# Scale and shift rows of two LayerNorms: loaded as 4 KB rows and spread by GpSimd

## What was changed

Each vector is loaded once, into partition 0 of the tile, 4 KB. GpSimd waits for both rows of a norm and copies each of them to all 128 partitions with `partition_broadcast`. ScalarE (first norm) and VectorE (second norm) now wait for GpSimd's semaphore instead of the DMA's. The spread of the first norm stands in GpSimd's order ahead of its two subtractions for the rounded rest of the normalised rows, the second after its last `affine`.

```diff
@@ SyncE
             load_part(sp, 3)
-            sp.dma_start(ln1p[:, 0, :], a["ln1_g"][0].partition_broadcast(P)).then_inc(s_lnp, 16)
-            sp.dma_start(ln1p[:, 1, :], a["ln1_b"][0].partition_broadcast(P)).then_inc(s_lnp, 16)
+            for i, name in enumerate(("ln1_g", "ln1_b")):
+                sp.dma_start(ln1p[0:1, i, :], a[name][0:1]).then_inc(s_lrow, 16)
             sp.wait_ge(s_ohalf, 1)
...
             sp.wait_ge(s_acc, TB)
-            sp.dma_start(ln1p[:, 0, :], a["ln2_g"][0].partition_broadcast(P)).then_inc(s_lnp, 16)
-            sp.dma_start(ln1p[:, 1, :], a["ln2_b"][0].partition_broadcast(P)).then_inc(s_lnp, 16)
+            for i, name in enumerate(("ln2_g", "ln2_b")):
+                sp.dma_start(ln1p[0:1, i, :], a[name][0:1]).then_inc(s_lrow, 16)
@@ GpSimd
+            def spread(n):
+
+                pool.wait_ge(s_lrow, 32 * n)
+                link(pool.partition_broadcast(ln1p[:, 0, :], ln1p[0:1, 0, :]))
+                pool.partition_broadcast(ln1p[:, 1, :], ln1p[0:1, 1, :]).then_inc(s_lspr, 1)
+
+            spread(1)
             for t in range(TB):
                 pool.wait_ge(s_h1hi, t + 1)
...
             for t in range(TB):
                 pool.wait_ge(s_z1, 2 * t + 2)
                 affine(t, acc, ln1p, s_acc)
+            spread(2)
@@ ScalarE
-            act.wait_ge(s_lnp, 64)
+            act.wait_ge(s_lspr, 1)
             act.activation(lflat, lflat, ACT.Copy, scale=ALPHA).then_inc(s_lnA, 1)
@@ VectorE
             dve.wait_ge(m_acc, pairs * 4 + 2)
-            dve.wait_ge(s_lnp, 96)
+            dve.wait_ge(s_lspr, 2)
             for i in range(4):
                 dve.wait_ge(m_c, pairs * 4 + i + 1)
                 merged(i).then_inc(s_accd, 1)
```

More of the change, by code:

```diff
@@ L267, in hybrid_trunk_kernel @@
         s_lnp = sem("ln_params_loaded")
+        s_lrow = sem("output_ln_rows_loaded")
+        s_lspr = sem("output_ln_rows_spread")
         s_brlo = sem("branch_split")
```

## What the kernel has to compute

```python
h = layer_norm(x, ln_in_g, ln_in_b)
# combined projection, four mixers (pooling, forgetting attention,
# indexer-selected sparse attention, convolution), gated merge
up = jnp.einsum('bsnc,ncd->bsnd', branches, w_branch[l])
g = jax.nn.sigmoid(gate.reshape(B, S, N_BRANCH, D) + b_gate[l].reshape(N_BRANCH, D))
mixed = jnp.sum(g * up, axis=2) @ w_out[l]
h = layer_norm(DEEPNORM_ALPHA * h + mixed, ln1_g[l], ln1_b[l])
# 4 groups of 4 experts: the best group, then its best two; experts are 1024 -> 512 -> 1024
moe = hier_moe(h, router_g[l], router_g_b[l], router_e[l], router_e_b[l],
               expert_w_gate[l], expert_w_up[l], expert_w_down[l])
h = layer_norm(DEEPNORM_ALPHA * h + moe, ln2_g[l], ln2_b[l])
```

## The kernel as it stood

| what | us |
|---|---|
| median of 3 runs | 465.68 (465.43 to 467.22) |
| the profiled execution's own time | 464.87 |
| its span in the profile | 463.1 |
| TensorE matmul busy | 442.0 (95%) |
| VectorE busy | 251.3 (54%) |
| ScalarE busy | 173.3 (37%) |
| GpSimd busy | 63.4 (14%) |
| DMA, mean over the span | 304 GB/s, 140.96 MB |

### Profiler output for the unedited kernel

One profiled execution on the slowest core, in us unless ns is written; L12 is line 12 of the kernel. 1 busy time (PEld: TensorE's weight loads), 2 busy tenths in 40 slices (PEclk: granted clock), 3 DMA queues, 4 the chain that ended last, 5 costly groups with the idle time before them and its releaser, 6 DMA issues.

```text
span 463.1 us, 6957 instructions
## 1 busy us (share of the span) xinstructions
PE 442.0 (95%) x2770; PEld 304.5 (66%) x2770; DVE 251.3 (54%) x518; ACT 173.3 (37%) x280; POOL 63.4 (14%) x71
## 2 busy tenths in 40 slices
PE   6999999999999999999989999999999999999890
PEld 6889999999999999998844434443444435442230
DVE  5079959989987776996771413231421413231147
ACT  4176476445575677262662101111132101111035
POOL 8974920000000000000135300000000000000000
PEclk9999999999999999999999999999999999999996
DMA  8993534533555544999869999999999999999952
GB/s 250 306 329 116 183 128 147 181 129 147 181 183 183 183 147 150 402 420 356 359 263 374 405 425 419 421 423 418 422 421 422 420 418 425 422 419 423 420 246 91
DMA packets 39216, 140.96 MB, mean 304 GB/s; under 512 B 6745, under 2 KB 10994, under 8 KB 26897
## 3 DMA queue, kind: packets, MB, share of 16 engines
q1 hardware_dynamic: 37856, 138.72, 77.0%
q10 hardware_dynamic: 752, 1.58, 1.0%
q0 software_dynamic: 576, 0.23, 0.3%
HBM read 139.47 MB, written 1.05 MB: 303 GB/s over the span
## 4 chain that ended last, share of the span: by engine, by line
PE 82%; DMA 8%; SPq 5%; DVE 2%; ACT 1%; issue 1%; DVEq 0%; ACTq 0%
PE bank L1142 20%; PE bank L1420 18%; PE bank L1444 10%; PE bank L1052 6%; DMA ring<-in_expert_w_down_dram 6%; PE bank L1282 5%; SPq L472 5%; PE bank L1023 4%; PE bank L1271 4%; PE bank L1357 3%; PE bank L1367 2%; DMA ring<-in_w_in_dram 2%; PE bank L1263 1%; PE bank L1065 1%; PE bank L1077 1%; PE bank L1174 1%
## 5 line engine op out<-in xcount | busy, mean ns | idle before, releaser
L1420 PE MATMUL bank<-ring,gates 128*64 128x512 f32 x512 | 113.5, 594 | 3.9 <-DMA ring<-in_expert_w_up_dram 2.4
L1142 PE MATMUL bank<-rounded 128*128 128x256 f32 x768 | 95.0, 284 | 0.0
L1142 PEld LDWEIGHTS bank<-rounded 128*128 128x128 f32 x768 | 92.8, 192 | 0.8 <-issue 0.7
L1420 PEld LDWEIGHTS bank<-ring,gates 128*64 128x64 f32 x512 | 35.9, 137 | 72.8 <-issue 66.7
L1444 PE MATMUL bank<-ring,gates 128*64 128x512 f32 x256 | 57.8, 597 | 0.1
L1589 DVE TENSOR_TENSOR rounded<-ring,rounded 128x1024 fp32r<-128x1024 f32 x32 | 37.0, 1217 | 9.3 <-ACT rounded L732 9.3
L1444 PEld LDWEIGHTS bank<-ring,gates 128*64 128x64 f32 x256 | 17.2, 136 | 33.6 <-issue 29.9
L2014 DVE TENSOR_TENSOR rounded<-bank,rounded 128x512 fp32r<-128x512 f32 x16 | 11.1, 691 | 45.6 <-ACT rounded L952 36.4
L732 ACT ACTIVATE rounded<-ring 128x1024 fp32r<-128x1024 f32 x32 | 31.2, 1056 | 4.1 <-PE bank L1052 4.1
L2002 DVE SCALAR_TENSOR_TENSOR gates<-gates,bank 128x512 f32<-128x512 f32 x8 | 6.0, 748 | 48.9 <-PE bank L1420 48.9
L1052 PE MATMUL bank<-rounded 128*128 128x256 f32 x240 | 29.6, 284 | 0.0
(11 more groups left out here) (287 smaller groups left out, 587.5 us busy)
## 6 DMA issues: line engine op xcount, KB each, us to landing
ring<-in_expert_w_gate_dram SPq DMA_DIRECT2D x32, 1024.0 KB, 18.0
ring<-in_expert_w_up_dram SPq DMA_DIRECT2D x32, 1024.0 KB, 18.5
ring<-in_expert_w_down_dram SPq DMA_DIRECT2D x32, 1024.0 KB, 19.8
ring<-in_w_in_dram SPq DMA_DIRECT2D x10, 2048.0 KB, 7.9
ring<-in_w_branch_dram SPq DMA_DIRECT2D x2, 2048.0 KB, 8.0
ring<-in_w_out_dram SPq DMA_DIRECT2D x2, 2048.0 KB, 10.4
ring<-in_w_in_dram SPq DMA_DIRECT2D x3, 1024.0 KB, 14.8
ring<-in_w_in_dram SPq DMA_DIRECT2D x1, 1280.0 KB, 9.4
```

What stands on the lines that cost most here:

```text
L1142: last = pe.matmul(bank[:, b, c * T:(c + 1) * T], w[wpart][:, k, at:at + P], hT_part[hpart][:, k, :], start=(k == 0 and hpart == wpart), s ...
L1420: done = pe.matmul(bank[CAP * e:CAP * e + CAP, part % 2, :], xg[:, FC * h + k, c:c + CAP], w[:, e, k * HALF:(k + 1) * HALF], start=(h == 0 ...
```

## Measured

The edit cost 2.1% of the run time.

The changed kernel takes 475.90 us (median of 4 runs, 474.99 to 476.41) against 465.56 us: 1.0207 times the kernel before, 95% interval 1.0177 to 1.0236. That is 10.3 us slower, where 0.5 us was forecast. The profiled execution took 476.0 us and has a span of 474.3 us, 11.2 us more than the profiled execution before; the medians differ by 10.3 us.

The account below looks back on a forecast made before the run. The prediction held that the old row loads end last at neither place, with the last expert weights releasing TensorE at 445.81 us. It summed 465.7 + 0.5 delay - 0 gain = 466.2 us, range 464.6 to 471.0.

Parts of the forecast that it names:

- GpSimd, idle otherwise, spreads them: First norm's rows: GpSimd copies the small rows in two 2.36 us passes, 4.7 us, which was said to fit.
- The forecast's strongest rival: Second norm, tail: each spread costs two passes, ending at 455.4, merges 4.3 us late, 470.0 us; chance four in ten.
- The 3.4 us to spare for ScalarE at the first norm: First norm: ScalarE scales the rows, then idles 3.36 us until TensorE releases it at 223.81, leaving room for the spread.
- Tail: Second norm's rows: land near 446, spread by about 450.7, with waits around 451.3; VectorE's merges need them from 451.17.
- The forecast 0.5 us of delay: Second norm, tail: spread rows ready around 451.3 for merges at 451.17, taken as 0.5 us added to the time.
- No gain from 2 MB less DMA: Both places: removed loads count 0; a gain over 0.5% needs weights 2.3 us earlier; faster given 0.06.

Follow-up runs that it names:

- experiment 7: Changed kernel, with the spread's routine set, left by the previous execution, named for building the identity matrix; ordinary set fetched only before the first iota: 472.47 us, ratio 1.0136.

## Afterwards

### Why the prediction was wrong

The main cause: what the spreads leave in GpSimd at the end of an execution makes it stand still at the start of the next. In the changed kernel MODIFY_POOL_CONFIG records stand ahead of both spreads (72.1 and 269.3 us) and at the subtractions between them (227.1 us), and where a fetch ended GpSimd's idle time last in the runs here, that time was 5.5 to 13.2 us. The last record in an execution is the one ahead of the second spread. The first stands at the first select, which builds the identity matrix that TensorE needs first: PE's first matmul, at 13.20 us, is released by it. In the profile GpSimd stands still from 1.40 to 12.86 us where the kernel before went on after 0.24 us. Adding only "load the ordinary set" at the very end of the changed kernel brought it to 465.82 us, ratio 1.001 (0.9984 to 1.0035) to the kernel before; adding only "load the other set" at the end of the kernel before made that one 475.67 us, with no spread in it. So the measured loss of 10.3 us comes from what is left behind. Any effect of the spreads and the loads themselves lies within that interval, -0.7 to +1.6 us.

How 11.5 us of standing still become 11.1 us in the profiled executions (476.0 against 464.87 us), by the start times of the same work in the two profiles:

| work | before | after | later by |
|---|---|---|---|
| GpSimd's select for the identity matrix | 1.39 | 12.86 | 11.47 |
| first matmuls of the input projection | 12.29 | 21.11 | 8.82 |
| w_out matmuls | 204.26 | 214.50 | 10.24 |
| matmuls that wait for the router's choice | 233.76 | 244.01 | 10.25 |
| first matmuls with expert weights | 238.29 | 249.05 | 10.76 |
| last down weights used | 445.81 | 456.90 | 11.09 |

In the kernel before, TensorE had also waited behind the identity for normalised rows and for its weights (0.88, 0.55 and 1.17 us); in the kernel after these were there by then, which hides 2.65 us. Then 1.42 us are lost again: GpSimd's normalisation passes are late too, and stretch one more of VectorE's 1.21 us passes to 3.37 us, with TensorE waiting behind. Another 0.51 us arises ahead of the first expert matmuls. These are the pieces of the chain of work that ended last there (start us, us, what), after and then before:

```profile
244.86 0.43 PE bank L1358 x2
245.29 0.93 PE bank L994 x4
246.22 2.80 PE bank L1367 x16
```

```profile
234.64 0.77 DVE rounded L1905 x2
235.46 1.23 PE bank L1357 x8
236.71 1.03 ACT gates L928 x2
237.74 0.55 issue
```

TensorE had idled 1.5 us just before these in both kernels (until 244.01 and 233.76). In the kernel after its granted clock then was 0.50 of full speed from 245.3 to 246.2 us and 0.66 from there to 249.05, in the kernel before 1.00 throughout. The slow matmuls before 246.22 cost the 0.5 us; the 16 behind them took 2.80 us, but from their start to the first expert matmul is 2.83 us in both kernels, since the kernel before had to wait for ScalarE there. The change is not the cause of this dip: it also shows with the ordinary set loaded back at the end (16 matmuls in 3.33 us, at a clock of 0.57), which is not slower than the kernel before, and in the kernel before itself with four fetches put in that start only later (3.59 us, at 0.53). What makes it come and go stayed open. The last 0.33 us arise between 373 us of the profile after, where the shift is still 10.75 us, and the last weights. The kernel's own time moves with the clock as well: 25 executions of the kernel before ran from 463.88 us at a mean granted clock of 0.993 to 467.67 us at 0.987.

Point by point:

- "GpSimd, idle otherwise, spreads them", costed as passes alone. This is the step that failed. The prediction took the copying to all partitions as two 2.36 us passes of an idle engine and put the start of the kernel at nothing. The passes' own duration was even priced too high (1.3 to 2.0 us was measured in the changed kernel). Left out were the fetches around a spread (11.2 us of idle time between the first spreads and the subtractions), and that what an execution ends with shows at the start of the next. In its place the runs showed GpSimd idle for 11.7 us ahead of the identity matrix, and for 12.1 us in a kernel with no spread.
- The forecast's strongest rival, at 470.0 us with four chances in ten, allowed for a one-time cost, but "in the tail". No run shows one there: the fetch ahead of the second spread did not lengthen the tail, for GpSimd reached that point 186 us before the rows landed, and the two spreads then took 1.30 us each. The cost came at the other end of the program, which the diff doesn't touch and where nothing looked related. The traces give the fetches a length, 5.5 and 5.9 us for the set of `partition_broadcast` in a calm stretch, 7.7 and 8.5 us for the ordinary set there, up to 13.2 us beside traffic; and the record MODIFY_POOL_CONFIG shows where they stand.
- The 3.4 us to spare for ScalarE at the first norm: right, it still idles 3.4 us there. What the prediction overlooked is tighter: GpSimd's subtractions, 11.2 us after the spread, stand behind the fetch of the ordinary set. In the changed kernel that just fits, for ScalarE released them last; in two other runs this fetch ended last and took 10.6 and 11.3 us. The profiles name no instruction that waited for the subtractions themselves, but where they began late they met short VectorE instructions of the routing and stretched them (0.16 to 1.40 us with only the first norm spread, 0.33 to 1.55 us with its spreads doubled), and the routing's matmuls came 1.1 and 1.2 us later. In the measured times, ratios 1.0016 and 1.0026 to the kernel before, neither is clearly there.
- Tail: right, and better than forecast. It put the landed rows near the last weights and the spreads' end near the merges. The rows landed by 455.29 us, 1.6 us ahead of the last weights' use; the spreads ended 4.3 us before VectorE's merges. The forecast 0.5 us of delay isn't there.
- No gain from 2 MB less DMA: right. With the leftover set mended, the kernel is as fast as before and not faster (interval 0.9984 to 1.0035). No version run here beat the kernel before.

### What to carry to other kernels

Before giving GpSimd an operation of a new kind, ask whether a set is named for it, where another is named behind it, and which set the kernel leaves behind; the MODIFY_POOL_CONFIG records by line show where, and a fetch took 5.5 to 13.2 us here. End the program with the set that its first select is given: here one line at the end, hidden beside the tail, was worth 10 us of 476. When a kernel gets slower, compare the starts of the first few instructions too, not only the places that the diff touches.

### What the runs showed of the hardware beyond that

- What an execution names last lasts into the next: one instruction at the end made GpSimd idle 12.12 us ahead of the first select in the kernel before, and took that time from 11.72 to 0.48 us in the changed kernel. Naming the set that is there costs little that shows: 0.24 us of idle time at the identity, as in the kernel before, when the changed kernel asked for the set that it had left, and 0.48 or 0.49 us in the five runs that changed sets on their way and ended with the ordinary one.
- Fetching a set took longer beside the streaming of weights. Each gap with the DMA rate during it: the set of `partition_broadcast` 5.5 us at 77 GB/s and 5.9 at 226, against 9.2 at 420 and 9.3 at 421. The ordinary set 7.7 us at 85 GB/s and 8.5 at 184, against 12.5 at 415 and 13.2 at 413; 10.6 and 11.3 us at 354 and 356 behind a spread. The rate alone does not give the length: at the start of the kernel the ordinary set took 9.0 us at 122 GB/s and 11.7 at 284, but 8.1 us ahead of an iota near 7 us, at 318. What else counts stayed open.
- A VectorE TENSOR_TENSOR of 128x1024 (rounded<-ring,rounded) took 1.21 us alone and 3.37 us when it met a GpSimd TENSOR_TENSOR of 128x1024 (hn), which itself went from 2.36 to between 3.2 and 3.6 us in experiment 7. With four such meetings the kernel took 472.47 us although the identity was on time. The VectorE pass was lengthened by 2.16 us, nearly a whole GpSimd pass, and GpSimd's there by up to 1.20 us, a whole VectorE pass. Which of the two waits for the other, and for what, the profile does not name.
- Holding back large loads was no loss here, and more than that. With the weight loads started 8.8 us later the changed kernel took 473.18 instead of 475.9 us, because the fetch that it waited for was shorter by 2.7 us.
